# Hybrid decoder block: a written plan for the attention pass over all tiles, no block choice where all blocks fit, another first tile, and the first inputs and positions fetched by the pass before

## The chip, the cores and the metric

The kernel runs on all 8 cores of one Trainium2 chip. The batch of 16 sequences is cut into 2 sequences of 2048 tokens for each core; the cores run the same program on their own data and exchange nothing. The metric is the time of one execution in device microseconds, as its slowest core shows it. The profile is of core 7, the slowest of the profiled execution.

## The reference

For each sequence of 2048 tokens with 1024 channels:

```
h   = rmsnorm(x)
P   = h @ w_in        # retention q,k,v,gate | nsa q, three k/v pairs, gates | ga, gb
y_A = retention(...) @ w_ret_o
y_B = nsa(...) @ w_nsa_o
x   = x + (sigmoid(ga) * y_A + sigmoid(gb) * y_B) @ w_out
x   = x + conv_ffn(rmsnorm(x))
out = rmsnorm(x)
```

The attention part (nsa) has 8 query heads in 2 groups, head size 64. Each query attends in three ways, and the three results are weighted by gates and added:

```
compressed: 127 compressed keys (blocks of 32 tokens, stride 16), softmax, causal
imp       = sum of its probabilities per block of 64 tokens and group
            (first, current and previous block forced, later blocks excluded)
selected  : the 8 blocks of 64 tokens with the highest imp, causal
window    : the last 512 tokens
```

A query among the first 512 tokens of its sequence has at most 8 blocks at or before it, so all of them are chosen, whatever imp is.

## The kernel before, in words

The kernel is one program in three passes, `pass_a`, `pass_b` and `pass_f`, each a block in which the five engines (TensorE, ScalarE, VectorE, GpSimd, SyncE) run their own instruction streams and meet through semaphores; a block starts on every engine when all engines have ended the one before. Pass A does the first norm, the projections, the retention and the compression of keys and values. Pass F is the feed-forward part. Pass B, the attention with both merges, is the one that is changed.

Pass B works on 16 tiles (`NTL`), each of two subtiles of 128 queries: `at(n, sub)` gives for subtile 0 the block i = 15 - n of the core's second sequence (s = 1) and for subtile 1 the block i = n of its first (s = 0), so that each tile has about the same number of key blocks. For a tile TensorE does, in the names of the plan: `q` (query projection of the 256 tokens, four pieces of 8 matmuls, copied into the tiles QT by ScalarE `qea` and VectorE `qev`), and for each subtile `c_score` (compressed scores), `c_pi` and `c_po` (their products, after ScalarE's exponential `c_exp` and VectorE's mask `c_mask`), VectorE's choice `c_top` and the transpose `c_selT` with the copy `c_sel` of the chosen blocks into the rows of QT that mask out the others. Then follow the pairs, one for each subtile, group, kind (window or selected) and key block: a score matmul `A` (L1318), ScalarE's exponential `X` (L1401), for blocks on an edge VectorE's mask `B` (L1489), and the product `C`, four matmuls (L1333). Scores have three banks (`scb`), the exponentials seven buffers (`pe_`), the products two banks. When an accumulator is done, VectorE scales it (`D`, L1498 to L1501) and GpSimd adds it (`S`, L1549); after the last, GpSimd casts the sum (`nso`). Then come `otr` (transpose), `gb` (the gate, L1274), `no` (output projection of the attention, L1350), GpSimd's `merge` (L1567) and `wo` (the last projection, L1358, two pieces of four matmuls for each bank), which VectorE adds to x (L1524).

The order is written out by a planner, `b_order`. For each tile it calls `run` with three lists: the pairs of tile n, the head (`prologue`) of tile n + 1 and the end (`epilogue`) of tile n - 1. It keeps a clock for each engine, adds a fixed 0.2 us to every finish, and picks among the items that are ready the one whose list is least far on; a tile's lists are used up before the next tile's are opened. Products follow their score by a fixed number of pairs, 3, or 5 where there is a mask. The engines then go through the resulting list in its order, and each instruction waits on semaphores for what it needs.

At the border of the passes SyncE's stream at the end of pass A fetches the weights WG and WO and, last, the inputs of the first two tiles (`halves`, L912); pass B begins with VectorE's and GpSimd's clears of rows in QT and in the key tiles (L1406, L1530 to L1537), after which SyncE fetches the positions (`positions`, four small transfers per tile), masks, and the keys and values of sequence 1 and then of sequence 0.

## Time and profile before

| What | us |
|---|---|
| median of 3 runs (lowest and highest) | 2470.47 (2468.52 to 2731.34) |
| profiled execution, its own time | 2468.74 |
| span of core 7, first to last instruction | 2467.2 |
| pass A | 0 to 790 |
| pass B | 797.1 to 1540 |
| pass F | 1540 to the end |
| TensorE busy over the span | 2375.9 (96%) |
| VectorE, ScalarE, GpSimd busy over the span | 1402.9, 1324.5, 369.6 |

The table of stretches of the profile tells how long each engine is busy in a stretch. A matmul's row is longer than the distance to the next one, since matmuls overlap, so busy time on TensorE does not mean that it runs at its own rate; the number of its instructions in a stretch does. In 40 equal slices of the span TensorE is at seven tenths in the first and around 760 us, and at nine in most others. The granted clock is at nine tenths or more in every slice but the two from 740 to 863 us, where it is at eight.

### The profile page before, as it was taken

How to read it: one execution, taken by the hardware profiler on the slowest of the kernel's cores; microseconds unless marked ns; L12 is line 12 of the kernel's file. 1: busy time of each engine (PE TensorE's matmuls, PEld its weight loads, DVE VectorE, ACT ScalarE, POOL GpSimd, SP SyncE). 2: the span in 40 equal slices, each digit the busy share in tenths (PEclk: the TensorE clock that was granted, in tenths of full speed). 3: DMA queues.
4: the chain of work that ended last, by engine and by line, in shares of the span. 5: the costliest groups of instructions: out<-in, count | busy, mean ns of one | idle time of the engine just before them, and what ended most of it. 6: DMA issues, size and time to landing. Idle time of an engine off the chain costs nothing. (4 is left out here: it accounts for less than half of the span.)

```text
span 2467.2 us, 60822 instructions; the slowest of 8 cores (2455.4 to 2467.2 us)
## 1 busy us (share of the span) xinstructions
PE 2375.9 (96%) x20992; PEld 1748.9 (71%) x20992; DVE 1402.9 (57%) x3169; ACT 1324.5 (54%) x3151; POOL 369.6 (15%) x537
## 2 busy tenths in 40 slices
PE   6999999999997799999999998999999999999998
PEld 4778777778776466766666665777777777777776
DVE  2445455455452666576666673566666666655555
ACT  3445455455452676776777774444445444444444
POOL 1112112111101222222222322000000000000000
PEclk9999999999998899999999999999999999999999
DMA  9956756638228522323223225611221111111110
GB/s 177 178 104 99 122 87 104 121 63 124 68 62 207 127 62 87 96 81 101 63 62 96 62 87 176 193 44 52 56 57 44 44 44 50 46 44 44 44 44 35
DMA packets 189851, 213.38 MB, mean 86 GB/s; under 512 B 113968, under 2 KB 159152, under 8 KB 185552
## 3 DMA queue, kind: packets, MB, share of 16 engines
q1 hardware_dynamic: 185872, 171.63, 24.7%
q0 software_dynamic: 3680, 37.87, 12.5%
q8 instruction: 175, 2.87, 0.5%
q14 instruction: 124, 1.02, 0.1%
HBM read 182.28 MB, written 82.35 MB: 107 GB/s over the span
## 5 line engine op out<-in xcount | busy, mean ns | idle before, releaser
L1401 ACT ACTIVATE s_pe<-psf 128x512 bf16<-128x512 f32 x824 | 439.9, 603 | 148.2 <-PE psf L1318 83.5
L1776 PE MATMUL psf<-s_wdn,s_uT 128*128 128x512 bf16 x1408 | 306.5, 379 | 0.0
L1776 PEld LDWEIGHTS psf<-s_wdn,s_uT 128*128 128x128 bf16 x1408 | 137.8, 98 | 162.7
L1798 ACT COPY psf<-s_halo 128x2 f32<-128x2 f32 x308 | 50.3, 163 | 377.1 <-PE psf L1764 374.2
L454 PE MATMUL psf<-s_AR,s_hTA 128*128 128x512 bf16 x1024 | 233.4, 379 | 0.9 <-DMA s_AR<-w_in 0.9
L1843 DVE SCALAR_TENSOR_TENSOR s_t<-psf,s_cw,s_t 128x256 f32<-128x256 f32 x352 | 169.6, 482 | 88.0 <-ACT s_t L1801 84.1
L1808 ACT ACTIVATE s_ge<-s_t,s_cb 128x256 f32<-128x256 f32 x352 | 178.9, 508 | 52.0 <-DVE s_t L1844 51.1
L1844 DVE SCALAR_TENSOR_TENSOR s_t<-psf,s_cw,s_t 128x256 f32<-128x256 f32 x352 | 170.3, 484 | 37.8 <-DVE s_t L1843 1.4
L1333 PEld LDWEIGHTS bank<-s_VS,s_pe 128*128 128x128 bf16 x2176 | 127.7, 98 | 69.0 <-issue 7.5
L454 PEld LDWEIGHTS psf<-s_AR,s_hTA 128*128 128x128 bf16 x1024 | 99.3, 98 | 105.6 <-issue 1.4
L1801 ACT ACTIVATE s_t<-psf,s_cw 128x256 f32<-128x256 f32 x352 | 169.1, 481 | 0.6
L1549 POOL TENSOR_TENSOR s_ONS<-s_ONS,s_ft 128x256 f32<-128x256 f32 x128 | 96.6, 755 | 385.9 <-DVE s_ft L1501 385.9
L1333 PE MATMUL bank<-s_VS,s_pe 128*128 128x65 bf16 x2176 | 150.7, 194 | 2.8 <-ACT s_pe L1401 2.2
L1318 PE MATMUL psf<-s_QT,s_KV 100*128 100x512 bf16 (+1 forms) x412 | 148.1, 381 | 3.4 <-ACT s_pe L1401 2.7
L1851 DVE TENSOR_TENSOR s_uT<-s_ge,psf 128x256 bf16<-128x256 f32 x352 | 144.7, 411 | 7.5 <-ACT s_ge L1808 7.1
L1358 PE MATMUL psf<-s_WO,s_maTN 128*128 128x512 bf16 x512 | 128.1, 386 | 7.8 <-POOL s_maTN L1567 4.1
L476 PE MATMUL psf<-s_hTA,s_WG 128*128 128x256 bf16 x1024 | 121.3, 275 | 2.3 <-DMA s_WG<-w_in 2.3
L444 PE MATMUL psf<-s_hTA,s_AR 128*128 128x256 bf16 x1024 | 118.8, 276 | 2.4 <-DMA s_AR<-w_in 2.4
L476 PE MATMUL psf<-s_roT,s_WO 128*128 128x256 bf16 x1024 | 119.1, 273 | 1.5 <-DVE s_roT L742 1.5
L476 PEld LDWEIGHTS psf<-s_hTA,s_WG 128*128 128x128 bf16 x1024 | 100.2, 99 | 17.4 <-issue 2.5
L444 PEld LDWEIGHTS psf<-s_hTA,s_AR 128*128 128x128 bf16 x1024 | 100.7, 99 | 15.1 <-issue 2.6
L476 PEld LDWEIGHTS psf<-s_roT,s_WO 128*128 128x128 bf16 x1024 | 99.5, 98 | 12.9 <-issue 1.6
(234 smaller groups left out, 4663.5 us busy)
## 6 DMA issues: line engine op xcount, KB each, us to landing
s_xt<-x SPq DMA_DIRECT2D x48, 512.0 KB, 4.1
x_scr<-s_xt SPq DMA_DIRECT2D x32, 512.0 KB, 4.2
out<-s_osb SPq DMA_DIRECT2D x32, 512.0 KB, 2.7
wup_scr<-w_up POOLq DMA_DIRECT2D x16, 704.0 KB, 13.9
s_X<-x SPq DMA_DIRECT2D x16, 512.0 KB, 21.5
hT_scr<-s_hTA SPq DMA_DIRECT2D x16, 512.0 KB, 18.2
ma_scr<-s_maT SPq DMA_DIRECT2D x16, 512.0 KB, 15.3
s_maTN<-ma_scr SPq DMA_DIRECT2D x32, 256.0 KB, 4.4
```

What stands on the lines that cost most here:

```text
L444: ins = eng.matmul(bank[:, dh * TT:(dh + 1) * TT], lhsT=wr[:, sec, kc, col:col + 128], rhs=hTs[b][:, kc, :], start=(kc == 0), stop=(kc == 7))
L454: ins = eng.matmul(bank[:, :], lhsT=hTs[b][:, kc, cs], rhs=wr[:, sec, kc, :], start=(kc == 0), stop=(kc == 7))
L476: ins = eng.matmul(bank[:, dc * TT:(dc + 1) * TT], lhsT=w[:, part, kc, col:col + 128], rhs=rhs[:, kc, :], start=(kc == 0), stop=(kc == 7))
L1318: eng.matmul(scb[(p - 1) % 3][:, :].rearrange("p (r t) -> p r t", r=4), lhsT=KT[0:KD[g], j * 128:(j + 1) * 128], rhs=QTs[b][g][0:KD[g], :, ...
L1333: ins = eng.matmul(acc[(d - 1) % 2][:, r * 65:(r + 1) * 65], lhsT=pe_[(p - 1) % 7][:, r * 128:(r + 1) * 128], rhs=V1[:, j, g, :], start=(f ...
L1401: eng.activation(out=pe_[(p - 1) % 7][:], in_=scb[(p - 1) % 3][:, :], func=AF.Exp, scale=0.125).then_inc(s_exp, 1)
L1776: ins = eng.matmul(pd[:, :], lhsT=uT[:, fc, sub * 128:(sub + 1) * 128], rhs=wdn[:, fc, half * 512:(half + 1) * 512], start=(fc == 0), stop ...
L1801: eng.activation(out=t1r[(xi[lab] - 1) % 3][:], in_=pa[:, 2:2 + TT], func=AF.Copy, scale=cw[:, fc * 3 + 2:fc * 3 + 3]).then_inc(s_t1, 1)
L1808: eng.activation(out=ger[(m - 1) % 2][:], in_=t1r[(m - 1) % 3][:], func=AF.Gelu_apprx_tanh, bias=cb[:, fc:fc + 1]).then_inc(s_ge, 1)
L1843: dve.settle(eng.scalar_tensor_tensor(out=t1[:], in0=pa[:, 1:1 + TT], scalar=cw[:, fc * 3 + 1:fc * 3 + 2], in1=t1[:], op0=ALU.mult, op1=AL ...
L1844: eng.scalar_tensor_tensor(out=t1[:], in0=pa[:, 0:TT], scalar=cw[:, fc * 3:fc * 3 + 1], in1=t1[:], op0=ALU.mult, op1=ALU.add).then_inc(s_r ...
L1851: eng.tensor_tensor(out=uT[:, fc, :], in0=ger[(m - 1) % 2][:], in1=banks[bank_of[("b", t, fc)] % 8][:, 0:TT], op=ALU.mult).then_inc(s_rd, 1)
```

## The change

There are five edits.

1. The planner. `b_order` no longer runs tile by tile. All pairs of all tiles stand in one list, all heads in a second, all ends in a third. Each item has a place in tiles (`where`, or the tile's number and the share of it that is done, shifted by `OFF`), and the item with the lowest place that is ready is taken. A product is owed as soon as its score is taken and goes first once its exponential or mask is finished by the planner's clock plus 0.15. Hand-over times depend on the two engines (`seen`), durations are given anew, and more dependencies are known, such as the buffers of earlier tiles.
2. No choice where all blocks fit. A subtile with i < 4 (`easy`) has no `c_top`, `c_selT` and `c_sel`. The rows that mask blocks out have to be zero there: they are cleared (`c_clr`, VectorE) where the buffer held a choice before, in three cases.
3. The first tile. `SEQUENCE` puts tile 12 first, whose subtile 0 has i = 3; the others follow in their old order.
4. The border. SyncE fetches the inputs of the first two tiles and the first tile's positions late in pass A, ahead of WG. For this the two query tiles QT of even tiles share their memory with pass A's normed input (`QX`), and GpSimd clears their rows there. WO is fetched in pass B behind the keys and values. At the start of pass B the clears are divided anew between VectorE and GpSimd, and the constants are fetched one by one, each with its own semaphore.
5. The last projection. The first piece of each `wo` waits for the merge of the first four channel blocks only, the second for the last; in the last tile the first pieces of three banks stand ahead of their second pieces.

```diff
+SEQUENCE = [12] + [n for n in range(16) if n != 12]
...
+                    if (t, lab[2]) == (NTL - 1, 0):
+                        pool.wait_ge(s_tr, ti[("tr", NTL - 1, 1)])
+                        pool.wait_ge(s_std, n + 1)
+                        pool.settle(eng.memset(xn[0][64:96, :], 0.0))
+                        eng.memset(xn[1][0:64, :], 0.0).then_inc(self.s_z0, 1)
+                        pool.wait_ge(self.s_z0, 1)
...
-                    if t == NTL - 1:
-                        eng.dma_start(out=self.WO[:], in_=self.wout_scr).then_inc(self.s_wo, 16)
                 elif lab == ("ga", NTL - 1, 3):
+                    for b in range(2):
+                        sp.wait_ge(s_h[b], 16 * (NTL // 2))
+                    sp.wait_ge(s_xn, 2 * NTL)
+                    for n in range(2):
+                        self.halves(eng, self.XT[n], self.hT_scr, n, self.s_hb[n])
+                    sp.wait_ge(self.s_z0, 1)
+                    self.put_positions(eng, [x[:].rearrange("p (r t) -> p r t", r=4) for x in self.QX], 0, self.s_q0)
                     sp.wait_ge(s_gen, gi[lab])
                     eng.dma_start(out=self.WG[:], in_=self.wgb_scr).then_inc(self.s_wg, 16)
-            for b in range(2):
-                sp.wait_ge(s_h[b], 16 * (NTL // 2))
-            sp.wait_ge(s_xn, 2 * NTL)
-            for n in range(2):
-                self.halves(eng, self.XT[n], self.hT_scr, n, self.s_hb[n])
...
+        m = SEQUENCE[n]
+        s, i = ((1, 15 - m), (0, m))[sub]
...
+    def easy(self, n, sub):
+        return self.at(n, sub)[1] < 4
+    def clears(self, n, sub):
+        return n >= 2 and self.easy(n, sub) and not self.easy(n - 2, sub)
...
-        LA, RING = 3, 7
-        AHEAD = (1.0, 0.7, 1.0)
-        SLACK = 0.3
-        LAT = 0.2
+        RING = 7
+        OFF = {"main": 0.0, "begin": 0.25, "end": -0.1}
+        SLACK = 0.05
+        LATE = 0.15
+        END = {"ACT": 0.12, "DVE": 0.08, "POOL": 0.02, "SP": 0.0}
...
+        def seen(f, eng):
+            at = fin[f]
+            if by[f] == "PE":
+                return at if eng == "PE" else at + (0.4 if f[0] == "A" else 0.3)
+            if by[f] == eng:
+                return at - END[eng] if f[0] == "X" else at + 0.06
+            return at + (0.3 if eng == "PE" else 0.12)
...
+            for x in owed:
+                item = product(*x)
+                r = ready_at(item)
+                if r is not None and r + LATE <= now:
+                    pick = (item, x)
+                    break
...
+            if na < len(self.plist):
+                item, masked = pair(na)
+                heads.append((where[na] - OFF["main"], item, "main", None))
+            if nb < NTL:
+                for st in begin[nb]:
+                    if st:
+                        heads.append((nb - 1 + did["begin"] / size["begin"][nb] - OFF["begin"], st[0], "begin", st))
+            if ne < NTL:
+                for st in end[ne]:
+                    if st:
+                        heads.append((ne + 1 + did["end"] / size["end"][ne] - OFF["end"], st[0], "end", st))
...
-                    pe.wait_ge(s_gd, gd[("c_sel", n, sub)])
+                    if self.clears(n, sub):
+                        pe.wait_ge(s_clr, cli[("c_clr", n, sub)])
+                    elif not self.easy(n, sub):
+                        pe.wait_ge(s_gd, gd[("c_sel", n, sub)])
...
-                    pe.wait_ge(s_mer, mgi[("merge", n, 6)])
+                    pe.wait_ge(s_mer, mgi[("merge", n, 6 if piece else 2)])
...
-            for g in range(2):
-                ins = eng.memset(QTs[0][g][(64, 0)[g]:(96, 64)[g], :, :], 0.0)
-            ins.then_inc(s_zero[0], 1)
+            eng.memset(KWT[1][1][0:64, :], 0.0).then_inc(s_kd, 1)
...
-            sp.wait_ge(s_zero[0], 1)
-            positions(0)
+            constants("c_cmask")
             load_window(1)
+            constants("c_caus")
             load_selected(1)
-            sp.wait_ge(s_zero[1], 1)
-            positions(1)
+            constants("c_far", "c_impB")
             load_window(0)
             load_selected(0)
+            sp.wait_ge(s_zero, 1)
+            self.put_positions(eng, QTs[1], 1, s_qa[1])
+            eng.dma_start(out=self.WO[:], in_=self.wout_scr).then_inc(self.s_wo, 16)
```

How the change moves instructions is shown at three places. A row gives line, operation, tiles, shape, count, and in brackets the semaphores it waits for; line numbers of the new kernel are higher.

SyncE at the border of pass A and pass B (X are the first inputs, hT_scr the normed input in memory, c_qaug the positions, WG and WO weights, ma_scr the retention's result). Before:

```order
L884 DMA s_WG<-wgb_scr 128x8192 [waits r_gen]
L258 DMA s_AR<-k_scr 64x2048 [waits r_gen,r_kv0,r_kv1]
...
L879 DMA ma_scr<-s_maT 1024x1x256 [waits r_gd]
L881 DMA s_WO<-wout_scr 128x8192
L912 DMA s_X<-hT_scr 128x8x128 [waits r_h0,r_h1,r_xn]
L912 DMA s_X<-hT_scr 128x8x128 x3
L894 UNCONDITIONAL_BRANCH [waits r_st]
```

With the change:

```order
L924 DMA s_X<-hT_scr 128x8x128 [waits r_h0,r_h1,r_xn]
L924 DMA s_X<-hT_scr 128x8x128 x3
L944 DMA s_QX<-c_qaug 4x4x128 [waits z0]
L944 DMA s_QX<-c_qaug 4x4x128 x3
L900 DMA s_WG<-wgb_scr 128x8192 [waits r_gen]
L263 DMA s_AR<-k_scr 64x2048 [waits r_gen,r_kv0,r_kv1]
...
L890 DMA ma_scr<-s_maT 1024x1x256 [waits r_gd]
L905 UNCONDITIONAL_BRANCH [waits r_st]
```

The four input fetches moved from the end of the stream to ahead of WG, the positions came with them, and WO left the pass.

TensorE in the middle of pass B, at the last projection of the fifth tile (L1358, now L1448, with its scores L1318, now L1408, and products L1333, now L1423). Before:

```order
L1333 MATMUL psf<-s_VW,s_pe 128x65 x4
L1318 MATMUL psf<-s_QT,s_KV 128x512
L1333 MATMUL psf<-s_VW,s_pe 128x65 x8
L1318 MATMUL psf<-s_QT,s_KV 128x512
L1333 MATMUL bank<-s_VS,s_pe 128x65 x4
L1318 MATMUL psf<-s_QT,s_KV 128x512
L1333 MATMUL bank<-s_VS,s_pe 128x65 x4
L1318 MATMUL psf<-s_QT,s_KV 128x512
L1333 MATMUL bank<-s_VS,s_pe 128x65 x4
L1318 MATMUL psf<-s_QT,s_KV 128x512
L1297 MATMUL psf<-s_VCO,s_cpe 128x64 x8
L1358 MATMUL psf<-s_WO,s_maTN 128x512 x12
```

With the change:

```order
L1448 MATMUL psf<-s_WO,s_maTN 128x512 x4
L1423 MATMUL bank<-s_VS,s_pe 128x65 x4
L1408 MATMUL psf<-s_QT,s_KV 128x512
L1448 MATMUL psf<-s_WO,s_maTN 128x512 x4
L1423 MATMUL psf<-s_VW,s_pe 128x65 x4
L1423 MATMUL bank<-s_VS,s_pe 128x65 x4
L1448 MATMUL psf<-s_WO,s_maTN 128x512 x4
L1423 MATMUL bank<-s_VS,s_pe 128x65 x4
L1408 MATMUL psf<-s_QT,s_KV 128x512 x2
L1423 MATMUL bank<-s_VS,s_pe 128x65 x4
L1408 MATMUL psf<-s_QT,s_KV 128x512
L1387 MATMUL psf<-s_ident,s_SELB 96x128
```

A stretch of scores and products alone, followed by twelve projection matmuls in a row, has become an alternation of one or two scores and four projection matmuls.

TensorE at the end of pass B, the last tile's last projection. Before:

```order
L1358 MATMUL psf<-s_WO,s_maTN 128x512 [waits a_ga,a_mer]
L1358 MATMUL psf<-s_WO,s_maTN 128x512 x7
L1358 MATMUL psf<-s_WO,s_maTN 128x512 [waits a_gd]
L1358 MATMUL psf<-s_WO,s_maTN 128x512 x7
L1358 MATMUL psf<-s_WO,s_maTN 128x512 [waits a_gd]
L1358 MATMUL psf<-s_WO,s_maTN 128x512 x7
```

With the change:

```order
L1448 MATMUL psf<-s_WO,s_maTN 128x512 [waits a_ga,a_mer]
L1448 MATMUL psf<-s_WO,s_maTN 128x512 x3
L1448 MATMUL psf<-s_WO,s_maTN 128x512 [waits a_gd]
L1448 MATMUL psf<-s_WO,s_maTN 128x512 x3
L1448 MATMUL psf<-s_WO,s_maTN 128x512 [waits a_gd]
L1448 MATMUL psf<-s_WO,s_maTN 128x512 x3
L1448 MATMUL psf<-s_WO,s_maTN 128x512 [waits a_mer]
L1448 MATMUL psf<-s_WO,s_maTN 128x512 x11
```

The semaphore a_mer counts the merges; three groups of four matmuls now lie between the wait for an earlier merge and the wait for the last.

## Rows read from the trace of the kernel before

**Rows 1.** Stretches: length, busy (instructions) of PE, PEld, DVE, ACT, POOL, clock, DMA share, GB/s.

```profile
790.00:870.00 80.00, 56.48 (x563) 36.42 (x564) 44.43 (x124) 44.42 (x86) 20.69 (x19) 0.85 0.58 129
870.00:1475.00 605.00, 587.34 (x6376) 404.35 (x6375) 399.52 (x1028) 445.66 (x852) 166.04 (x193) 1.00 0.27 80
1475.00:1541.00 66.00, 55.28 (x487) 36.93 (x486) 26.18 (x57) 29.89 (x56) 20.98 (x24) 0.92 0.58 175
```

**Rows 2.** In order of time: start, us, engine, line, operation, count, idle before.

```profile
784.86 11.74 SPq L912 DMA_DIRECT2D s_X<-hT_scr  x4
...
789.71 0.33 ACT L632 CAST s_VCO<-psf 127x64 bf16<-127x64 f32 x2 [0.21 <-PE psf L519]
...
797.13 1.80 POOL L1530 MEMSET s_KWT<- 32x2048 bf16 x1 [41.93 <-POOLq L894]
797.40 0.91 DVE L1406 MEMSET s_QT<- 32x1024 bf16 x1 [15.51 <-PEq L894]
...
798.27 8.60 PE L1265 MATMUL psf<-s_X,s_AR 128*128 128x256 bf16 x56 [8.64 <-DMA s_X<-hT_scr]
...
799.56 2.83 SPq L1598 DMA_DIRECT2D s_QT<-c_qaug  x4
...
803.11 1.80 POOL L1537 MEMSET s_KST<- 32x2048 bf16 x1
```

**Rows 3.** Two stretches with a full DMA queue, columns as in group 1.

```profile
784.00:799.00 15.00, 5.88 (x70) 4.93 (x67) 1.35 (x2) 3.64 (x9) 1.80 (x1) 0.79 1.05 227
...
805.00:842.00 37.00, 25.33 (x263) 15.79 (x260) 25.03 (x71) 20.64 (x41) 6.26 (x5) 0.91 0.96 201
```

**Rows 4.** In order of time, the third tile's input and its use, 834 to 860 us.

```profile
834.18 1.31 SPq L912 DMA_DIRECT2D s_hTB<-hT_scr  x2
...
850.24 1.03 PE L1265 MATMUL psf<-s_hTB,s_AR 128*128 128x256 bf16 x8
...
858.33 1.60 PE L1283 MATMUL psf<-s_QT,s_KCM 100*112 100x512 bf16 x3 [2.76 <-DVE s_QT L1421]
```

**Rows 5.** The stretch behind that wait, columns as in group 1.

```profile
858.00:864.00 6.00, 5.67 (x44) 2.87 (x45) 3.30 (x11) 3.96 (x8) 2.31 (x3) 0.50 0.01 1
```

**Rows 6.** Waits of TensorE, 870 to 1475 us; total, times, longest.

```profile
PE psf L1333 <- DVE s_pe L1489: 3.1, 5, 1.4
PE psf L1283 <- DVE s_QT L1421: 2.3, 6, 0.7
PE psf L1358 <- DVE s_QT L1474: 2.2, 3, 1.7
PE psf L1358 <- POOL s_maTN L1567: 1.5, 3, 0.7
...
PE psf L1297 <- DVE s_cpe L1431: 1.1, 3, 0.7
```

**Rows 7.** Waits of TensorE, 1475 to 1541 us.

```profile
PE psf L1333 <- DVE s_ft L1501: 2.7, 1, 2.7
PE psf L1358 <- POOL s_maTN L1567: 2.6, 1, 2.6
PE bank L1333 <- ACT s_pe L1401: 2.2, 1, 2.2
```

**Rows 8.** In order of time, single runs of each kind of matmul, and of exponentials.

```profile
753.06 3.66 PE L476 MATMUL psf<-s_hTA,s_WG 128*128 128x256 bf16 x32
...
832.55 5.99 ACT L1401 ACTIVATE s_pe<-psf 128x512 bf16<-128x512 f32 x12 [0.23 <-PE bank L1333]
...
846.14 0.28 PE L1333 MATMUL bank<-s_VS,s_pe 128*128 128x65 bf16 x4
...
849.57 0.41 PE L1333 MATMUL bank<-s_VS,s_pe 128*128 128x65 bf16 x8
...
1509.29 1.03 PE L1358 MATMUL psf<-s_WO,s_maTN 128*128 128x512 bf16 x4
```

**Rows 9.** VectorE by line, 797 to 1541 us: busy us, mean ns, idle before.

```profile
L1474 DVE CAST s_QT<-psf 32x512 bf16<-32x512 f32 x64 | 43.8, 684 | 2.6 <-PE psf L1304 1.2
```

More of the change, by code:

```diff
@@ L1028, in product @@
+        def product(p, masked):
             n, sub, g, sel, j = p
@@ L1051, in group @@
                 last = i == pieces - 1
-                others = [(ev, engine, ev_us, [lab])] + list(more) if last else []
+                others = [(ev, engine, ev_us, [lab] + list(after))] + list(more) if last else []
                 out.append((lab, us, follow if i == 0 else [], (name, ev), others))
@@ L1126, in b_order @@
-            run(pairs_of(n), begin, end)
-        run([], [], epilogue(NTL - 1))
+            if n >= 2:
+                waiting.append((("ldq", n), "SP", 0.0, [("A",) + self.pairs[n - 2][-1]]))
+                waiting.append((("ldh", n), "SP", 0.0, [("gb", n - 3, 6, 1), ("q", n - 3, 1, 1)] if n >= 3 else []))
+            for sub in range(2):
+                if self.clears(n, sub):
+                    waiting.append((("c_clr", n, sub), "DVE", 0.7, [("A",) + self.pairs[n - 2][-1]]))
+            if 4 <= n < 8:
+                waiting.append((("ldw", n), "SP", 0.0, [("A",) + self.pairs[n][0]]))
```

348 lines of the change are left out of this document (197 added, 151 removed).

## The prediction

> **What bounds the kernel now.** First comes the table of stretches of the profiled core [rows 1]: the second pass is three stretches, 790 to 870, 870 to 1475 and 1475 to 1541 us, and TensorE is busy in 56.5 of 80, 587.3 of 605 and 55.3 of 66 us. The passes before and behind are not re-planned, so what can change lies in these 751 us and in the few fetches at the end of the first pass. Then the rows of the start in order of time [rows 2]: the first pass does its last work at 790.0 us (ScalarE's two casts from 789.71), but SyncE is still handing out the four fetches of the first inputs, from 784.86 for 11.74 us to 796.6, so every engine starts the second pass at 797.13, and the first matmul is at 798.27, when the input has landed. Then the transfer rates [rows 3]: the queue is full from 784 to 799 (227 GB/s) and again from 805 to 842 (201 GB/s). The last thing fetched in that second stretch is the third tile's input, issued at 834.18, and its projection is reached at 850.24 [rows 4]; just behind it the clock is granted at 0.50 for 6 us [rows 5], the lower of its two levels, 1.2 GHz, after TensorE had stood still for 2.8 us. Last come the waits of the other two stretches [rows 6, 7].
>
> In the middle stretch busy time hides part of the loss, since a matmul's row is longer than the distance to the next. I take distances from rows [rows 8]: 32 matmuls of 256 columns take 3.66 us, or 0.109 us each; four of 512 columns take 1.03 with the last of them 0.38, so 0.217 each; eight of 65 columns take 0.41 and four 0.28, so 0.13 for the four of one product. A tile has on average 51.5 score matmuls, 51.5 products of four, 128 of 256 columns, 36 more of 512 and 42 small ones at some 0.033: 87.5 x 0.217 + 51.5 x 0.13 + 128 x 0.109 + 1.4 = 41.1 us, in 463.5 matmuls. The 6376 matmuls of the middle [rows 1] are 13.76 tiles, 565 us of work, so 40 of 605 us are lost: 17.7 as visible idle time, 22 hidden. TensorE bounds this stretch at 93% of its own rate; nothing else is near (ScalarE 446, VectorE 400 of 605).
>
> **Part 1, the end of the first pass and the start.** Before, SyncE issued WO (2 MB) and then the four input fetches; now the inputs and the first positions are issued ahead of WG, and WO stands behind all keys and values in the second pass. So SyncE's queue is done with the first pass before 784.86, and the second pass can begin at 790.0 + 0.5 (796.6 to 797.13 was that step) = 790.5, TensorE at some 791. Each moved DMA: the four input fetches (1 MB) and four position fetches (2.8 us of issue in the row at 799.56 [rows 2]) delay WG by a few us at most; it was issued some 30 us before the second pass, where it is first read. POOL's two added clears of the first pass fall into its idle time. VectorE now clears two key regions at the start (96 rows) while POOL clears others.
>
> That does not give 7 us by itself, since the transfers bound the start. From 791.3 the queue has to move 704 KB of masks, 2 x 1048 KB of window and 2 x 1304 KB of selected keys and values, 2048 KB of WO, 512 KB of ma, 1024 KB of x and 512 KB of the third tile's input: 9.5 MB, or 9.76 million bytes. At 201 GB/s [rows 3] that is 48.6 us, so the third input lands at about 840, with a microsecond of latency 841. In front of the third tile's projection the new order holds all 52 scores of the first tile and 49 products, 31.4 us of work by the prices above, and its two waits (for the selected keys of sequence 1, 2.97 million bytes in, some 806; for those of sequence 0, some 818) leave it done by about 837. So TensorE is at that projection at 841. Before, its second quarter started at 850.24 with 30.0 us of work in front of it. Gain (850.2 - 841) + (31.4 - 30.0) = 10.6 us. Counted from the start of the last projection piece, the third tile's compressed scores stood 1.2 us of work behind it, waited 2.8 for VectorE [rows 4] and brought the low clock: 6 us at half speed, 2.9 us lost [rows 5]. They now stand 2.7 us behind it, but the wait for the third input can bring the low clock too: I take half of 5.7, 2.8. **Start: 13 us**; bounds: 6 if the input comes at 847, 18 if the queue runs at its 227 GB/s of [rows 3] (836, where TensorE's own work holds it) and no low clock follows.
>
> **Part 2, one plan over all tiles.** Where nothing but scores and products follow one another, TensorE needs 0.217 + 0.13 = 0.35 us a pair, and ScalarE's exponentials come every 0.50 us (twelve in 5.99 [rows 8]), so each pair beyond the first two (three score banks) costs 0.15. Counted over the orders, stretches of four and more scores with nothing else between them were 34 with 186 scores and are 9 with 58. Less two for each: 118 against 40, 78 x 0.15 = **12 us**, bounds 5 and 18. The second place in the order shows one.
>
> The output projection waited for the last merge, 1.5 us, and for the bank that a late VectorE held, 2.2 and more [rows 6]. Its first piece now asks for the merge of the channels it reads only, and the piece that needs the last merge stands 4 to 5 us of work behind that channel group's projection (mostly 2.8 to 4.6 for the first before); the merge path is 0.69 + 1.2 us and handovers. 4 us go. The compressed scores waited 2.3 us for VectorE's copy of q [rows 6]; in seven of 16 tiles they stood 1.2 to 2.7 us of work behind the start of the last projection piece, and now it is 3.2 or more in all but two. 2 us go. The products of the compressed scores waited for their mask 1.1 [rows 6], with 2.4 to 2.9 us of work in between in most tiles and 5.8 or more in most now: 1 goes. Dropping the choice where all blocks fit takes away 8 of 32 chains; their casts alone are 16 of 64 at 0.684 us [rows 9], 11 us of VectorE, 8 transposes of 0.06 us on TensorE. VectorE is not the bound, so I count only what waited behind it: 1 us. These visible 8 us stand for more: 22 hidden less the 12 of the pairs leaves 10 on 17.7 visible, factor 1.6, so 13. Against it: masked products stood at a median of 3.8 us of work behind their score and stand at 2.7, where score, exponential and mask need 0.4 + 0.6 + 0.49 and handovers, about 2, and more when VectorE is in a cast pair of 1.37. The visible wait of that kind is 3.1 us [rows 6]; I let it double, 5 with the factor. **Middle: 12 + 13 - 5 = 20 us**; bounds: 5 and 36 of the 40.
>
> **Part 3, the end.** The last output projection waited 2.6 us for a merge [rows 7]; three first pieces now stand before the ones that need it: 2.3 go. A product waited 2.7 us for VectorE's final scaling; the plan now keeps that in its books: half goes. The 2.2 us behind the two squares on ScalarE stay. **End: 4 us**, bounds 0 and 7.
>
> Sum 13 + 20 + 4 = 37. The profiled execution took 2468.74 us (span 2467.2, so 1.5 around it), 1.7 under the median of the runs shown, 2470.47. 2468.7 - 37 = **2432 us**. A measurement of this kernel tells a change from none at about 2%, 49 us: under 2421 is faster, above 2520 slower.
>
> [...] VectorE's clear and POOL's ran side by side from 797.4 to 798.3, and POOL's took 1.80 us, as it did alone at 803.11 [rows 2]. [...]
>
> The queue moved 227 and 201 GB/s with all eight cores fetching [rows 3]. [...]
>
> **Rivals.** A, the plan fills nearly everything (0.20): middle 36, start 18, end 7: 2408 us. For it: a wait-free order exists on paper, as TensorE has work of other kinds for every pair. Against: handovers vary. B, the middle moves little (0.20), since what was a bare stretch becomes waits behind tighter products: middle 2: 2450. C, the transfers are slower than in [rows 3], as WO now lies in front of ma, x and the third input (0.09): the third input at 847, start 6: 2439. D, slower than before (0.04): masked products decide. There are 176; if each waits 0.4 us beyond what I counted, 70 us: 2502. It decides from 0.21 us each (37 / 176); against it, only five such waits are seen now, the longest 1.4. E, the first pass pays (0.05): the 1 MB ahead of WG and of the second sequence's compression rows pushes those behind their readers by 1 MB / 227 GB/s = 4.6 us: 2436. The forecast's own case (2421 to 2444) has 0.42.
>
> **Numbers.** Faster: A and the lower rim of the forecast, 0.20 + 0.05 = 0.25. Slower by 2%: the upper part of D, 0.03. Within: 0.72. The range leaves out half of A and of B's upper half and D: 2406 to 2457.
>
> **What would show it.** Right: all engines start the second pass near 790.5, the wait for s_X gone; the queue full from 791 to 840 with the third projection at its end; in the middle stretch 463 matmuls in 42.5 us where it was 44.0; the wait for s_maTN at the last projection under 0.5. Wrong: a third projection later than 846 (C); L1423 waiting for masks for over 8 us (B, D); TensorE waiting before 790 (E).

## The result, and the profile after

| What | us |
|---|---|
| with the change, median of 4 executions (lowest to highest) | 2584.2 (2440.75 to 2770.95) |
| its profiled execution | 2441.16 |
| before, median of the same session (lowest to highest) | 2501.94 (2468.52 to 2731.34) |
| ratio to before, 95% interval | 0.9884 (0.9842 to 0.9927) |

In two of the four executions the cores of one die ran at a mean granted clock of 0.84 to 0.87 and took 2727 and 2771 us; the ratio and all that follows leave such executions out, on both sides, and of v9_no_rule's profiled one the slow die. Without them the kernel takes 2441 us, 1.2% or 28 us less than before; the interval is 18 to 39 us. The forecast was 37 us less, 2432.

To see where the 28 us lie I compare, on all eight cores, when TensorE's rows reach the same amount of its own work, and count from the last matmul of the first pass. Means over the cores: the **start** (to 46 us of TensorE's work, which is at 859 us of the span with the change and at 870 before) gained 10.6 us, the **middle** (to some 600 us of work, about 1455 and 1475) 9.2, the **end** (to the last instruction) 6.4. The first pass became 0.9 shorter by itself. Another price for the small matmuls moves up to 1 us from one stretch to the next. Forecast were 13, 20 and 4.

Stretches of core 7 (as [rows 1]; length, busy and instructions of PE, PEld, DVE, ACT, POOL, clock, DMA share, GB/s):

```profile
790.00:870.00 80.00, 68.05 (x703) 46.27 (x702) 45.07 (x118) 54.41 (x106) 21.11 (x21) 0.89 0.52 131
870.00:1475.00 605.00, 592.18 (x6490) 407.09 (x6486) 392.90 (x1011) 456.92 (x867) 176.00 (x203) 1.00 0.28 83
1475.00:1541.00 66.00, 58.06 (x482) 44.27 (x483) 32.45 (x65) 29.37 (x89) 9.67 (x15) 0.97 0.79 245
```

The middle holds 6490 matmuls where it held 6376 [rows 1]: 43.2 us for 463, where it was 44.0 and 42.5 was forecast. By the prediction's prices 575.6 of the 605 us are work, so 29.4 are lost, where it was 40: 12.8 visible (17.7 before) and 16.6 hidden (22 before).

The waits of TensorE in the middle, core 7 (line waited for, total, times, longest; as [rows 6]). L1408 are scores, L1423 products, L1448 the last projection, L1380 the products of the compressed keys:

```profile
PE psf L1423 <- DVE s_pe L1587: 3.0, 8, 0.8
PE psf L1380 <- DVE s_QX L1565: 2.0, 3, 1.1
PE psf L1380 <- DVE s_QT L1565: 1.3, 2, 0.7
PE psf L1408 <- ACT s_pe L1491: 1.1, 4, 0.3
PE psf L1448 <- POOL s_maTN L1665: 0.9, 4, 0.3
PE psf L1448 <- DVE s_xt L1622: 0.8, 1, 0.8
PE psf L1423 <- DVE s_ft L1599: 0.6, 1, 0.6
```

and a line of the same view before, which [rows 6] leaves out:

```profile
PE psf L1318 <- ACT s_pe L1401: 3.3, 12, 0.5
```

Three groups shrank: scores waiting for exponentials (3.3 to 1.1), the wait of the compressed scores for q (2.3 to nothing) and the last projection (2.2 and 1.5 to 0.8 and 0.9; under 0.5 was forecast for the 0.9). One is new: L1380 waits 3.3 us for a bank that VectorE still reads in its casts of the choice (L1565); before, the same products waited 1.4 us, for their mask and for another bank. Masks are as they were, 3.0 against 3.1.

The start, rows of core 7 in order of time (as [rows 2]):

```profile
789.53 0.34 SPq L1700 DMA_DIRECT2D s_cmask<-c_cmask  x1
789.53 1.80 POOL L1627 MEMSET s_KWT<- 32x2048 bf16 x1 [35.10 <-POOLq L905]
...
789.82 3.65 PE L1348 MATMUL psf<-s_X,s_AR 128*128 128x256 bf16 x32 [0.99 <-PEq L905]
...
800.37 0.38 PE L1408 MATMUL psf<-s_QX,s_KWT 100*128 100x512 bf16 x1 [3.95 <-DMA s_KWT<-c_kaug]
...
806.77 0.58 PE L1408 MATMUL psf<-s_QX,s_KST 100*128 100x512 bf16 x1 [2.92 <-DMA s_KST<-c_kaug]
...
817.94 0.28 PE L1423 MATMUL bank<-s_VS,s_pe 128*128 128x65 bf16 x4 [0.97 <-DVE s_pe L1587]
819.57 0.31 PE L1387 MATMUL psf<-s_ident,s_SELB 128*96 128x128 bf16 x1 [1.34 <-DVE s_SELB L1558]
...
823.33 1.40 SPq L924 DMA_DIRECT2D s_hTB<-hT_scr  x2
...
844.40 0.38 PE L1408 MATMUL psf<-s_QX,s_KV 128*128 128x512 bf16 x1
844.62 0.28 PE L1423 MATMUL bank<-s_VS,s_pe 128*128 128x65 bf16 x4
844.89 0.38 PE L1408 MATMUL psf<-s_QX,s_KV 128*128 128x512 bf16 x1
845.11 0.28 PE L1423 MATMUL bank<-s_VS,s_pe 128*128 128x65 bf16 x4
845.38 0.38 PE L1408 MATMUL psf<-s_QX,s_KV 128*128 128x512 bf16 x1
845.60 0.28 PE L1423 MATMUL bank<-s_VS,s_pe 128*128 128x65 bf16 x4
845.72 1.04 PE L1348 MATMUL psf<-s_hTB,s_AR 128*128 128x256 bf16 x8
```

All engines start at 789.5, and the wait for s_X [rows 2] is gone. The third tile's input is issued at 823.3, but its projection stands at 845.72, and not behind a transfer: ahead of it come scores with one product each and nothing else, 0.49 us apart (844.40, 844.89, 845.38): ScalarE's pace, where TensorE needs 0.35.

Stretches of the same core, columns as above:

```profile
799.00:830.00 31.00, 22.89 (x184) 14.21 (x185) 14.04 (x41) 15.19 (x30) 3.73 (x6) 0.72 1.00 255
...
802.00:805.00 3.00, 1.85 (x11) 1.10 (x9) 1.01 (x2) 1.96 (x4) 0.00 (x0) 0.50 1.07 249
805.00:808.00 3.00, 1.23 (x17) 0.78 (x17) 0.17 (x1) 0.55 (x1) 0.00 (x0) 0.50 1.01 196
808.00:811.00 3.00, 3.00 (x24) 1.68 (x22) 2.30 (x8) 1.84 (x4) 0.00 (x0) 0.50 1.03 224
...
820.00:823.00 3.00, 3.00 (x16) 2.14 (x15) 1.75 (x3) 0.00 (x0) 1.33 (x2) 0.50 0.99 252
...
830.00:842.00 12.00, 11.01 (x137) 6.56 (x135) 9.86 (x30) 11.59 (x25) 0.98 (x1) 1.00 0.01 2
```

The queue is full until 830, at 255 GB/s where [rows 3] had 201, and then empty: the third input had landed 15 us before its use. TensorE did little in this time, at a mean clock of 0.72. From 802 to 811, behind the wait of 3.95 us and through the one of 2.92, the granted clock is 0.50, which is 1.2 GHz; from 820 to 823, behind two waits of 0.97 and 1.34, it is so again.

### The profile page after: what moved, and what is told of

It reads as the page before. It is cut to its first block and busy times, and to the rows that moved or that the text cites. A ratio compares the mean times of both kernels' runs of the same rounds, so it can differ in the third digit from the quotient of the medians.

```text
span 2439.6 us, 60871 instructions; the slowest of 8 cores (2432.9 to 2439.6 us)
## 1 busy us (share of the span) xinstructions
PE 2368.4 (97%) x20984; PEld 1743.8 (71%) x20984; DVE 1383.1 (57%) x3111; ACT 1328.6 (54%) x3151; POOL 369.5 (15%) x537
## 5 line engine op out<-in xcount | busy, mean ns | idle before, releaser
L1423 PEld LDWEIGHTS bank<-s_VS,s_pe 128*128 128x128 bf16 x2176 | 123.5, 98 | 62.2 <-issue 7.9
L1423 PE MATMUL bank<-s_VS,s_pe 128*128 128x65 bf16 x2176 | 142.5, 194 | 2.4 <-DVE s_pe L1587 1.5
L1448 PE MATMUL psf<-s_WO,s_maTN 128*128 128x512 bf16 x512 | 130.2, 379 | 3.2 <-POOL s_maTN L1665 1.9
L1867 PE MATMUL psf<-s_X,s_AR 128*128 128x256 bf16 x768 | 99.5, 273 | 1.9 <-PEq L1767 1.9
```

What stands on the lines that cost most here:

```text
L1423: ins = eng.matmul(acc[(d - 1) % 2][:, r * 65:(r + 1) * 65], lhsT=pe_[(p - 1) % 7][:, r * 128:(r + 1) * 128], rhs=V1[:, j, g, :], start=(f ...
L1867: ins = eng.matmul(pa[:, 2:2 + TT], lhsT=wup[fc][:, 0, kc, :], rhs=hTs[t % 2][:, kc, :], start=(kc == 0), stop=(kc == 7))
```

## The experiments

Each kernel was timed beside the kernel before on the same chip; the chip is not the same for all. Start, middle and end are differences to the change in us, taken from each kernel's profile as above (mean over eight cores); the text calls them its stages. A plus is time lost. The third pass is the same instructions in every kernel, and from its first matmul it takes 926.6 us on most cores of all of them. In the profiled executions of e7_small_adds, v1_fused and e6_wo6 its mean was 931.7, 929.2 and 928.5 (with the change 926.8), and that excess of 4.9, 2.4 and 1.7 us stands in their column "end" and comes from no edit.

| Kernel | ratio to before (95%) | start | middle | end |
|---|---|---|---|---|
| the change | 0.9884 (0.9842 to 0.9927) | 0 | 0 | 0 |
| e1_tile_plan | 0.9974 (0.9953 to 0.9996) | +7.5 | +9.9 | +5.1 |
| e2_border_back | 0.9919 (0.9900 to 0.9939) | +7.2 | 0.0 | -0.3 |
| e3_choice_all | 0.9916 (0.9897 to 0.9935) | +3.5 | +6.6 | -1.4 |
| e4_small_pool | 0.9817 (0.9798 to 0.9836) | -0.7 | -13.9 | -3.6 |
| e6_wo6 | 1.0057 (1.0040 to 1.0074) | -0.7 | +35.8 | +8.4 |
| e7_small_adds | 0.9852 (0.9809 to 0.9894) | -0.2 | -5.2 | +3.3 |
| v1_fused | 0.9858 (0.9825 to 0.9890) | +1.3 | -1.2 | 0.0 |
| v2_plan | 0.9803 (0.9759 to 0.9847) | -1.0 | -12.1 | -1.9 |
| v3_lock_rule | 0.9875 (0.9855 to 0.9894) | -0.5 | -0.5 | -0.8 |
| v4_durations | none | -0.1 | -2.0 | -2.7 |
| e5_late | 0.9854 (0.9830 to 0.9878) | -0.1 | -7.7 | +0.2 |
| v5_late | 0.9824 (0.9805 to 0.9843) | -0.2 | -11.4 | -3.1 |
| v6_slack0 | 0.9881 (0.9867 to 0.9896) | -0.5 | -1.6 | +0.2 |
| v7_plan_small | 0.9793 (0.9777 to 0.9810) | -0.3 | -17.3 | -4.4 |
| v8_recip_psum | 0.9808 (0.9794 to 0.9823) | -1.2 | -16.7 | -1.1 |
| v9_no_rule (cores 4 to 7) | 0.9840 (0.9824 to 0.9857) | -0.2 | -10.8 | -1.2 |

### The parts of the change, each undone

**The planner (e1_tile_plan).** `b_order` of the kernel before, in the changed kernel:

```diff
-        OFF = {"main": 0.0, "begin": 0.25, "end": -0.1}
-        SLACK = 0.05
-        LATE = 0.15
+        LA, RING = 3, 7
+        AHEAD = (1.0, 0.7, 1.0)
+        SLACK = 0.3
+        LAT = 0.2
...
+            run(pairs_of(n), begin, end)
```

> The changed kernel with the old planner: its tile-by-tile run, its fixed distances of 3 and 5 pairs and its flat 0.2 us; every other edit stays (first tile, no choice where all blocks fit, border, first projection piece on the earlier merge). Theory (the plan is worth what the waits in front of scores show: they fell from 16.1 to 6.9 us between the trace before and after, and 3 to 5 more at start and end): about 2453, 10 to 15 over the change. Rival (the border, the dropped choice and the earlier merge brought the whole gain, and the plan's own gain was eaten by new waits): 2441 to 2444.

Measured 2464 us, 22 over the change: more than theory or rival had. The plan carries most of the gain. Without it the other four edits together are worth 6 us. The 7.5 us at the start are not the order alone: edit 4 fetches the second tile's positions behind all keys, and the old order asks for them early (waits of TensorE, 784 to 870 us, core 7):

```profile
PE psf L1322 <- DMA s_QT<-c_qaug: 8.5, 1, 8.5
```

**The border (e2_border_back).**

```diff
-                    for n in range(2):
-                        self.halves(eng, self.XT[n], self.hT_scr, n, self.s_hb[n])
-                    sp.wait_ge(self.s_z0, 1)
-                    self.put_positions(eng, [x[:].rearrange("p (r t) -> p r t", r=4) for x in self.QX], 0, self.s_q0)
                     eng.dma_start(out=self.WG[:], in_=self.wgb_scr).then_inc(self.s_wg, 16)
...
+                    if t == NTL - 1:
+                        eng.dma_start(out=self.WO[:], in_=self.wout_scr).then_inc(self.s_wo, 16)
+            for n in range(2):
+                self.halves(eng, self.XT[n], self.hT_scr, n, self.s_hb[n])
```

> The changed kernel with the border as before: WO fetched behind the retention's last store, then the inputs of the first two tiles at the end of SyncE's stream of the first pass, positions at the start of the second pass. Theory (SyncE's hand-out of four fetches, 6 us of it behind the last work of the first pass, holds all engines): 5 to 8 us over the change, 2446 to 2449, with a wait for s_X in front of the first projection. Rival (the forecast's: transfers bound the start, and WO is then out of the second pass's queue, so the third tile's input comes as early or earlier): at most 3 us over, 2441 to 2444.

2449.9 us, a little over the theory's 2449, with 7 us lost at the start and none elsewhere, as the theory has it. SyncE's four fetches last from 786.25 to 798.0 there, and the wait is back (waits of TensorE, 784 to 870 us, slowest core):

```profile
PE psf L1348 <- DMA s_X<-hT_scr: 8.2, 1, 8.2
PE psf L1408 <- DMA s_KWT<-c_kaug: 4.9, 1, 4.9
```

That WO is then out of the second pass's queue gives nothing back, so the last transfers of that queue, the third input's among them, don't bound the start. The first ones do in part: TensorE waits for the keys here and in the change.

**The dropped choice (e3_choice_all).** `easy` returns False.

> The changed kernel, but every subtile makes its block choice, transposes it and copies it, as before (eight more chains, sixteen more casts of 0.684 us on VectorE). Theory (VectorE is not the bound; only what waits behind it counts): 1 to 3 us over the change, 2442 to 2444. Rival (VectorE's lateness is what makes the new waits in front of the products of the compressed keys, so more work on it costs more than its visible waits): 6 us or more over, from 2447.

Stages say 8.7 us over, the ratios 0.3% or 8, the times (2446.6 to 2441) 6: nearer to the rival than to the theory's 1 to 3. 6.6 of the 8.7 lie in the middle. At the start a choice that the change does without stops TensorE for 6.4 us at once (waits, 790 to 1475 us, core 7):

```profile
PE psf L1387 <- DVE s_SELB L1558: 9.0, 5, 6.4
```

That wait is for a choice that the change doesn't make at all; it doesn't tell what VectorE's load costs elsewhere. The forecast had 1 us for this edit.

**The earlier merge (e6_wo6).**

```diff
-                    pe.wait_ge(s_mer, mgi[("merge", n, 6 if piece else 2)])
+                    pe.wait_ge(s_mer, mgi[("merge", n, 6)])
```

> The changed kernel, but the first piece of each last projection waits for the last merge again, in the same order of instructions. Theory (the forecast's term: that wait was 1.5 us in the middle and 2.6 at the end, and the new order puts the first piece earlier than before): 3 to 8 us over the change, 2444 to 2449. Rival (the merge has long ended in most tiles): within 1 us of it.

Neither: 43 us over the change, slower than before. The plan puts first pieces where only the first merges have ended (waits in the middle, core 7):

```profile
PE psf L1448 <- POOL s_maTN L1665: 28.4, 12, 4.9
```

Twelve waits of up to 4.9 us. Plan and this line of code belong together; it is worth 43 us in the new order and cannot be priced by the 1.5 us that it showed in the old.

The four differences, 22, 7, 9 and 43 us, are far more than the 28 of the whole. They are no shares of it: each is what an edit is worth when the other four stand. The first tile (edit 3) and the new division of clears and constants have no run of their own.

### VectorE and GpSimd

In the trace after, one short operation of VectorE stands out (core 7, in order of time):

```profile
1082.12 0.17 DVE L1596 RECIPROCAL s_rdd<-bank 128x4 f32<-128x4 f32 x1
1082.35 1.16 POOL L1665 TENSOR_TENSOR s_maTN<-s_tmb,s_maTN 128x512 bf16<-128x512 f32 x1 [7.12 <-DVE s_tmb L1613]
1082.40 1.12 DVE L1597 TENSOR_TENSOR s_rdd<-s_rdd,s_SG 128x4 f32<-128x4 f32 x1
...
1084.33 0.97 POOL L1647 TENSOR_TENSOR s_ONS<-s_ONS,s_ft 128x256 f32<-128x256 f32 x1 [0.82 <-DVE s_ft L1599]
...
1084.74 1.38 DVE L1565 CAST s_QT<-psf 32x512 bf16<-32x512 f32 x2
```

A multiplication of 4 columns takes 1.12 us and ends as GpSimd's merge does, at 1083.52; alone it takes 0.163. The casts from PSUM at 1084.74 run beside GpSimd's add at their usual 0.69 each. It is so for the operations of VectorE with both operands in SBUF (masks, this multiplication, the compressed masks and some small ones of the choice and the gates) and for no other: in the middle of the kernel after they waited 79 times, 28.6 us in all, in the one before 63 times, 29.2 us. I call such a wait a collision, and the sum of them VectorE's excess.

**GpSimd's adds and merges cut to a sixteenth of their columns (e4_small_pool), then only the adds (e7_small_adds).** Both leave that part of the sum out.

```diff
-                    eng.tensor_tensor(out=dst, in0=dst, in1=ft[(d - 1) % 2][:], op=ALU.add)
+                    eng.tensor_tensor(out=dst[:, :, 0:4], in0=dst[:, :, 0:4], in1=ft[(d - 1) % 2][:, :, 0:4], op=ALU.add)
...
-                    eng.tensor_tensor(out=maT[:, cc:cc + 2, :], in0=tmb[(m - 1) % 2][:].rearrange("p (a n) -> p a n", a=2), in1=maT[:, cc:cc + 2, :], op=ALU.add)
+                    eng.tensor_tensor(out=maT[:, cc:cc + 2, 0:16], in0=tmb[(m - 1) % 2][:].rearrange("p (a n) -> p a n", a=2)[:, :, 0:16], in1=maT[:, cc:cc + 2, 0:16], op=ALU.add)
```

> The changed kernel with GpSimd's two kinds of adds cut to a sixteenth of their columns: the adds of scaled products (0.76 us) to 4 of 64 columns, the merges (1.2 us) to 16 of 256. That part of the sum is left out. Theory L (VectorE's operations with two operands in SBUF wait while GpSimd runs an add: they took 29.6 us more than the same ones alone, and TensorE's waits for masks and for banks held by VectorE come from it): masks at 0.42 us throughout, the waits of L1423 and L1380 fall by half, 4 to 8 us under the change, 2433 to 2437. Rival (VectorE has enough slack, and its excess costs nothing; the waits are the order's): under by at most 1.5 us.

> The changed kernel with only the adds of scaled products on GpSimd cut to 4 of 64 columns (0.76 us becomes about 0.25); the merges keep their 1.2 us. That part of the sum is left out. With both kinds cut the time fell by 17 us. Theory (VectorE's two-operand operations wait out whatever GpSimd runs, so the gain goes with the GpSimd time taken away, 60 of 110 us): about 9 us under the change, 2430 to 2434. Rival (the merges carry it, being longer and on the way to the last projection): at most 4 us under, from 2437.

2423.6 us, 17 under the change, over twice the theory's size; collisions fell to 7 with 1.2 us. With the adds alone the ratio is 0.3% lower, 8 us, in an interval of 20 us; by stages it is 2.1, or 7 without the 4.9 us that its third pass took longer, 5.2 of them in the middle. That is the theory's size, and more than the rival's 4. The two lines of VectorE in e4_small_pool, 870 to 1475 us (busy, mean ns):

```profile
L1587 DVE TENSOR_TENSOR s_pe<-s_pe,s_caus 128x512 bf16<-128x512 bf16 x117 | 49.9, 428 | 29.0 <-ACT s_pe L1491 28.5
...
L1597 DVE TENSOR_TENSOR s_rdd<-s_rdd,s_SG 128x4 f32<-128x4 f32 x118 | 19.7, 167 | 12.8 <-DVE s_rdd L1596 0.7
```

and in the kernel before:

```profile
L1489 DVE TENSOR_TENSOR s_pe<-s_pe,s_caus 128x512 bf16<-128x512 bf16 x114 | 55.4, 487 | 28.4 <-ACT s_pe L1401 28.1
...
L1499 DVE TENSOR_TENSOR s_rdd<-s_rdd,s_SG 128x4 f32<-128x4 f32 x110 | 26.2, 238 | 12.2 <-DVE s_rdd L1498 1.0
```

GpSimd's shorter operations also end sooner for those who wait for them, so e4_small_pool doesn't separate the two; v8_recip_psum below does, for a third of the excess. How much of the 17 us the collisions alone make is not shown.

**The adds done by VectorE (v1_fused).** Four operations per accumulator in place of one, GpSimd keeps the merges, and the plan of v2_plan below:

```diff
-                    eng.tensor_tensor(out=ft[(d - 1) % 2][:], in0=psv3[:, :, 0:64], in1=rd[:].unsqueeze(2).to_broadcast([128, 4, 64]), op=ALU.mult).then_inc(s_fin, 1)
+                    for r in range(4):
+                        ins = eng.scalar_tensor_tensor(out=to[:, r, :], in0=psv3[:, r, 0:64], scalar=rd[:, r:r + 1], in1=old[:, r, :], op0=ALU.mult, op1=ALU.add)
+                    ins.then_inc(s_fin, 1)
```

> The changed kernel without the adds and the casts on GpSimd: VectorE scales a finished product and adds it in one operation per head (four of 64 columns that read one operand from PSUM, one from SBUF), the last of them straight into the bf16 tile; the plan has the measured durations, no slack, and lets masks wait for a running merge. Only the merges are left on GpSimd. Theory (the collisions cost 17 us, more than half of them with adds and casts; the added work on VectorE, some 0.5 us x 128, lies in its idle time): 2425 to 2433. Rival (four small operations hold the product bank 0.5 us longer and VectorE's other work behind them, so products and banks wait): 2441 or more.

2443.6 us, and that with the better plan, so some 13 us lost against v2_plan (by stages, without the third pass): the rival. Each of the four took 0.277 us, 1.11 together for 0.42, which keeps the product's bank and VectorE's queue 0.7 us longer (870 to 1475 us):

```profile
L1604 DVE SCALAR_TENSOR_TENSOR s_nso<-bank,s_rdd,s_ONS 128x64 bf16<-128x64 f32 x214 | 46.1, 277 | 10.4 <-DVE s_rdd L1595 9.4 <-PE psf L1429 1.0
```

Collisions fell to 26, but work put on the engine whose lateness is the trouble cost more.

### What the plan lacked

The plan's durations for VectorE were below those of the trace (a mask 0.333 for 0.42, a bank's copy 0.6 for 0.68, two casts 1.31 for 1.38). **v2_plan** sets them right, drops the slack and adds a rule; **v3_lock_rule**, **v4_durations** and **v6_slack0** each do one of the three, **v9_no_rule** two.

```diff
-        SLACK = 0.05
+        SLACK = 0.0
...
-                others.append((("B",) + p, "DVE", 0.333, [("X",) + p]))
+                others.append((("B",) + p, "DVE", 0.42, [("X",) + p]))
...
                 at = max(free[w[1]], r)
+                if w[0][0] in ("B", "c_mask") and free["POOL"] > at:
+                    at = free["POOL"]
```

> The changed kernel, with nothing changed but numbers and one rule of the planner: VectorE's and GpSimd's durations as the trace has them (masks 0.42 for 0.333, copies of banks 0.68 for 0.6, the choice's casts 1.38 for 1.31, merges 1.16 for 1.11), no slack of 0.05 us, and a mask waits in the plan for a GpSimd operation that runs. Theory (the new waits in front of the products of the compressed keys and of masked products come from a plan that takes VectorE for earlier than it is): 3 to 8 us under the change, 2433 to 2438. Rival (a plan can't hit waits that move by tenths of a microsecond): 2439 to 2443.

> The changed kernel with one rule more in the planner and no number changed: a mask (of a pair or of the compressed products) on VectorE begins in the plan only when a GpSimd operation that runs has ended. The plan with this rule, measured durations and no slack together ran 15 us under the change. Theory (the collisions are what the plan lacks): 6 to 12 us under the change, 2429 to 2435. Rival (the durations are; a mask's turn hardly moves the order): at most 3 us under, from 2438.

> The changed kernel with the planner's durations for VectorE and GpSimd set to those of the trace (0.42, 0.68, 1.38, 0.69, 1.16), without the rule on collisions and with the slack of 0.05 us kept. Theory (the collisions are what the plan lacks): at most 5 us under the change, 2436 to 2441. Rival (the durations are): 8 us or more under, to 2433.

> The changed kernel with the planner's slack for heads and ends at 0 instead of 0.05 us, and nothing else. Theory (0.05 us keeps a ready item back by one step, and another is taken or TensorE stands; the three changes together gave 15 us, durations and the rule alone 5 and 2): 6 to 10 us under the change, 2431 to 2435. Rival (only with true durations does an item without slack find its input there): within 3 us of the change.

> Measured durations and no slack, without the rule on collisions. Theory (the rule alone moved 1 to 2 us, so it is worth little here): within 4 us of the plan with all three, 2425 to 2431. Rival (the three work only together): 2434 or more.

v2_plan: 2428 and 2431 us, 12 us under the change by these times and 15 by stages, more than expected. Alone, the rule gave 1.8 us, the durations 4.8 (two times, 2435.8 and 2437.2, too few for an interval), no slack 1.9. Durations and no slack together gave 12 (2429 us). So it is these two jointly, and the rule adds 3 by stages and nothing by the times; I had expected the rule to be the lever. v2_plan has about as many collisions as the change, 76 with 28.1 us, but its products of the compressed keys wait 1.3 us visibly where the change has 3.3, and none of its visible waits in the middle is for a mask:

```profile
PE psf L1450 <- DVE s_xt L1624: 1.2, 2, 0.7
PE psf L1382 <- DVE s_QX L1567: 1.0, 1, 1.0
...
PE psf L1382 <- DVE s_QT L1567: 0.3, 1, 0.3
```

**More room for products (e5_late, v5_late).** `LATE` 0.45 for 0.15 in the change, and 0.3 for 0.15 in v2_plan.

> The changed kernel with LATE 0.45 for 0.15: in the plan a product is taken only 0.45 us after its exponential or mask has ended by the planner's clock, so that it meets fewer late ones. Theory (tight products pay for VectorE's lateness, as the forecast's deduction and its rival on masked products had it; the waits in front of products are 12 us of the 39 lost in the middle stretch): 3 to 8 us under the change, 2433 to 2438. Rival (later products only shift the loss to the scores, which wait for buffers, and to the banks): within 2 us of it or over.

> The plan with measured durations, no slack and masks that wait for a running GpSimd operation, with LATE 0.3 for 0.15. Theory (once the plan knows the collisions, products need no more room): within 3 us of that plan with 0.15, so 13 to 18 us under the change, 2423 to 2428. Rival (handovers still vary by tenths of a microsecond): 3 us or more under that plan, to 2422.

e5_late: 7.6 us less by stages, 6 by its times, as the theory has it. v5_late: no different from v2_plan by stages (14.7 against 15.0 under the change), again the theory. Tight products did cost, and a plan with true durations makes up for it.

**Collisions under the better plan (v7_plan_small).** v2_plan with the cut of e4_small_pool.

> The plan with measured durations, the rule and no slack, and GpSimd's adds and merges cut to a sixteenth, as was done before on the changed kernel (18 us there). That part of the sum is left out. Theory (the better plan gives late results room, so it has taken the same loss once, and little is left for the collisions to cost): 3 to 8 us under that plan, 2419 to 2424. Rival (collisions and plan are separate losses, since that plan has as many collisions): 13 us or more under it, to 2414.

2419 us, 7 us under v2_plan by stages, some 10 by the times: about half of the 18 that the same cut gave before, at the upper end of the theory's range or over it, and under the rival's 13. So plan and collisions are in good part one loss seen from two sides; what is left are 7 to 10 us.

**One collision avoided (v8_recip_psum).** v2_plan with

```diff
+                    rp = acc[(d - 1) % 2][:, 264:268]
-                    dve.settle(eng.reciprocal(out=rd[:], in_=psv3[:, :, 64]))
-                    dve.settle(eng.tensor_tensor(out=rd[:], in0=rd[:], in1=SG[:, self.at(n, sub)[2], goff:goff + 4], op=ALU.mult))
+                    dve.settle(eng.reciprocal(out=rp, in_=psv3[:, :, 64]))
+                    dve.settle(eng.tensor_tensor(out=rd[:], in0=rp, in1=SG[:, self.at(n, sub)[2], goff:goff + 4], op=ALU.mult))
```

> The same plan, with the reciprocal of each finished accumulator written back into free columns of its PSUM bank, so that the multiplication by the gate reads one operand from PSUM and one from SBUF. Nothing is left out. Theory (only operations with both operands in SBUF wait for GpSimd): that multiplication takes 0.16 to 0.2 us in all its 128 instances, where it took up to 1.1, VectorE's excess falls by a third, and the time by 1 to 5 us, to 2422 to 2427. Rival (any second operand from SBUF waits): its longest stays near 1.1 us and the time at 2428.

The theory in each point but the time, which fell by a little more. The line of that multiplication in the middle, both banks:

```profile
L1600 DVE TENSOR_TENSOR s_rdd<-bank,s_SG 128x4 f32<-128x4 f32 x59 | 9.6, 163 | 6.1
L1600 DVE TENSOR_TENSOR s_rdd<-psf,s_SG 128x4 f32<-128x4 f32 x59 | 9.6, 163 | 6.5 <-DVE psf L1599 0.5
```

In the change the same line had a mean of 265 ns. 163 ns is its length alone, so nothing collides; VectorE's excess is 19.6 us for 28.1. The time is 2422 us, 4 under v2_plan by stages and 7 by the times, and the fastest whole kernel here: 1.9% under the kernel before, 19 us under the change.

## Why the prediction was right and wrong, step by step

**The step that failed is the sum of the middle, "12 + 13 - 5 = 20"**; measured were 9 to 10. I worked out each item's loss from the start times of core 7's matmul rows in the middle (the distance from the item before, less that item's price as in [rows 8]): 48.2 us before, 38.7 after. By kind:
- Scores: 16.1 before, 6.9 after, so 9.2 for the forecast's 12 of the pairs. The mechanism is right, the size a quarter too high.
- The 13 for visible waits: compressed scores gained 3.2 (forecast 3.2, 2 by 1.6) and the last projection 4.1 (forecast 6.4). But the products of the compressed keys, said to gain, lost: c_pi from 3.0 to 4.7 and c_po from 1.7 to 2.7, and the gate, the projection of the attention and the transposes of the choice lost 2 more. All wait for banks or inputs at VectorE.
- Masked and other products: 10.2 to 12.1, 2 lost where 5 were deducted; no visible wait doubled.

So all kinds but the scores sum to nothing, where 8 net were forecast. The error was to count each known wait as gone and to look for its successor in one place only, the masks. What was late next was VectorE, whose lateness the plan didn't know: v2_plan, which gives the plan the true durations and takes out the slack, gains 12 us in this stretch, and v8_recip_psum, which takes away a part of the lateness too, 17. The price of 1 us for the dropped choice came from the same counting (e3_choice_all: 8.7 by stages), and so did the 4 us for the earlier merge as a part of its own (e6_wo6: 43).

**The clears and the port.** The prediction saw VectorE's clear and GpSimd's side by side at full pace [rows 2], and no term of its sums is for the two engines holding each other up. For clears, which read nothing, the rows held again (1.80 and 1.76 us side by side at 789.5). But 29.2 us of such waiting stood in the trace before, some 20 of them in L1489 and L1499, which took 487 and 238 ns on average where they take 415 and 163 alone, and up to 1.39 and 1.13 us. The Trainium skill (SBUF — State Buffer, "SBUF: two separate sides") says who takes part: besides VectorE's operations in a mode with two ports, those "with two SBUF inputs (only against a GpSimd op that reads SBUF)". With that rule the trace of after and v8_recip_psum agree: 0.163 us with one operand in PSUM, up to 1.12 with none. So does a compressed mask in the trace before (core 7, in order of time), which has both operands in SBUF and took its usual 0.69 us beside a clear of GpSimd:

```profile
808.86 1.80 POOL L1537 MEMSET s_KV<- 32x2048 bf16 x1
...
809.49 0.69 DVE L1431 TENSOR_TENSOR s_cpe<-s_cpe,s_cmask 127x1024 bf16<-127x1024 bf16 x1
```

**The start, 13 forecast, 10.6 measured.** Right: all engines at 789.5 (forecast 790.5), the wait for s_X gone, and the border worth 7 (e2_border_back). Wrong is what bounds it then: the third projection came at 845.7, not 841, and not behind its input. The queue ran at 255 GB/s, not 201, and was done at 830. TensorE needed 56 us for the 31.4 us of work ahead, through three waits, two spells of the low clock and scores at ScalarE's pace; the sentence that it would be "done by about 837" was 9 us off. The trace before spoke against a bound by transfers already: the queue was empty from 842, and the third projection stood at 850.24 [rows 4] all the same:

```profile
842.00:852.00 10.00, 9.70 (x103) 6.03 (x104) 3.11 (x10) 9.18 (x19) 1.92 (x3) 1.00 0.01 2
```

No run shows the 847 of the lower bound and of rival C: with the change the input was there by 830.

**The end, 4 forecast, 6.4 measured**, within its bounds (waits of TensorE from 1475 us, core 7; as [rows 7]):

```profile
PE psf L1431 <- POOL s_nso L1659: 2.2, 1, 2.2
PE psf L1448 <- POOL s_maTN L1665: 1.9, 2, 1.0
PE psf L1440 <- DVE s_noT L1606: 0.9, 1, 0.9
```

The 2.6 us for the merge became two waits of at most 1.0, and the waits for VectorE's scaling (2.7) and for ScalarE (2.2, said to stay) are gone; one for GpSimd's last cast, 2.2, is new. No run takes these apart.

**The rivals.** A (the plan fills nearly all) did not happen, but 17 us more were to be had in the middle by better numbers in the plan and one operand moved. B (a gain of 2 in the middle as tighter products wait) was half right: e5_late shows that tightness cost 7.6 us, yet the middle gained 9. C had the right time, 2439, by luck: nothing was slow in the queue. D fell: visible waits for masks were 3.0 us, as before. E fell: on the mean of the cores the first pass was no longer than before.

## What to carry to other kernels

When an order is re-planned, don't cross out the waits of the old profile one by one: ask which engine hands over late in the new order, since its lateness comes back at another line. Put the trace's own durations into a planner before anything else: numbers 5 to 20% too low for one engine, with a slack of 0.05 us, cost 12 us here. And look at the spread of short VectorE operations with two operands in SBUF whenever GpSimd works: a result written to PSUM instead of SBUF can take the collision away; here the operation that writes it took some 10 ns more (L1599 in v8_recip_psum, 184 and 186 ns for 175 and 177).

## What the runs showed of the hardware

- A VectorE operation with both operands in SBUF waits until a GpSimd add or merge that runs has all but ended (0.163 us becomes 1.12, a mask's 0.42 up to 1.38); GpSimd's add waits likewise behind one (0.97 us, where the median is 0.73). With one operand in PSUM there is no waiting: v8_recip_psum's multiplication took 0.163 us on average in its 118 rows of the middle.
- Clears don't take part: GpSimd's 1.80 us beside VectorE's 1.76, and a compressed mask of VectorE with its usual 0.69 us beside a clear of GpSimd.
- With all eight cores fetching, core 7's queue moved 255 GB/s from 799 to 830 us, and core 6's 228; before the change a full stretch of core 7 had 201.
- Behind waits of 3.95 and 2.92 us for the keys, and again behind 0.97 and 1.34 for a mask and the choice, the granted clock was 0.50 (1.2 GHz) in the start, so that low clock did not come with the third input.
